# The output projection of a transformer block in four turns of 512 columns instead of eight units of 256

**Trace summary.** The page is one execution under the profiler, slowest core; times in us unless marked ns, Lnnn a source line. Parts: engine busy times, 40 slices in busy tenths (PEclk is TensorE's granted clock), DMA queues, the critical chain, the costliest instruction groups (busy, mean ns, idle before and its releaser), DMA issues.

```text
span 1870.8 us, 26110 instructions
## 1 busy us (share of the span) xinstructions
PE 1752.5 (94%) x9889; PEld 1061.9 (57%) x9889; DVE 764.6 (41%) x1438; ACT 411.3 (22%) x614; POOL 251.3 (13%) x125
## 2 busy tenths in 40 slices
PE   4589999999999999899799999999999999999995
PEld 0178888888899999799433333333333333333332
DVE  1033576676534433543553333333333333333334
ACT  1001111112332333333222122221212212122122
POOL 1000000000555555466000000000000000000000
PEclk8798999999999999899899999999999999999997
DMA  9986488778557775997799999999999999999994
GB/s 397 415 266 179 133 269 272 248 245 269 179 180 225 248 245 181 289 324 270 298 390 428 429 427 430 427 429 427 429 428 429 428 428 429 427 430 427 430 425 194
DMA packets 214259, 627.97 MB, mean 336 GB/s; under 512 B 8764, under 2 KB 184916, under 8 KB 185684
## 3 DMA queue, kind: packets, MB, share of 16 engines
q1 hardware_dynamic: 212272, 621.97, 86.2%
q10 hardware_dynamic: 1956, 5.60, 0.9%
HBM read 622.82 MB, written 2.10 MB: 334 GB/s over the span
## 4 chain that ended last, share of the span: by engine, by line
PE 63%; DMA 29%; DVE 4%; issue 1%; SPq 1%; ACT 0%; DVEq 0%; ACTq 0%
DMA weight_slots<-in_w_e_up 23%; PE bank_A L1212 16%; PE bank_A L854 12%; DMA weight_slots<-in_w_ada 6%; PE bank_L L1040 6%; PE bank_T L1195 5%; PE bank_A L1056 3%; PE bank_A L1057 3%; PE bank_A L1058 3%; PE bank_L L1158 2%; DVE ada_acc L1338 2%; PE bank_OM L1086 1%; PE bank_A L1097 1%; PE bank_T L1097 1%; PE bank_A L1098 1%
## 5 line engine op out<-in xcount | busy, mean ns | idle before, releaser
L1212 PE MATMUL bank_A<-weight_slots,region_m 128*64 128x512 f32 x2048 | 451.8, 594 | 15.9 <-DMA weight_slots<-in_w_e_up 14.5
L1212 PEld LDWEIGHTS bank_A<-weight_slots,region_m 128*64 128x64 f32 x2048 | 145.1, 137 | 302.0 <-issue 278.5
L854 PE MATMUL bank_A<-region_a,weight_slots 128*128 128x256 f32 (+1 forms) x1344 | 283.5, 372 | 2.3 <-DVE region_a L1370 2.2
L854 PEld LDWEIGHTS bank_A<-region_a,weight_slots 128*128 128x128 f32 x1344 | 249.9, 192 | 33.1 <-issue 6.6
L1195 PE MATMUL bank_T<-weight_slots,region_m 128*64 128x512 f32 x1024 | 232.3, 596 | 1.9 <-DVE region_m L1795 1.9
L1338 DVE SCALAR_TENSOR_TENSOR ada_acc<-weight_slots,c_T,ada_acc 128x256 f32<-128x256 f32 x360 | 188.7, 524 | 12.9
L1774 DVE TENSOR_TENSOR x_resid<-x_resid,bank_OM 128x512 f32<-128x512 f32 x126 | 81.0, 684 | 273.0 <-PE bank_OM L1182 273.0
L524 POOL TENSOR_TENSOR weights_low<-weight_slots,weights_high 128x1024 fp32r<-128x1024 f32 x64 | 159.7, 2506 | 194.6 <-ACT weights_high L678 192.8
L1056 PE MATMUL bank_A<-h_high,weights_high 128*128 128x256 f32 x512 | 148.7, 290 | 4.0 <-DVE h_low L1522 4.0
L1195 PEld LDWEIGHTS bank_T<-weight_slots,region_m 128*64 128x64 f32 x1024 | 70.7, 137 | 134.7 <-issue 132.6
L1058 PE MATMUL bank_A<-h_high,weights_low 128*128 128x256 f32 x512 | 145.9, 285 | 0.0
(11 more groups left out here) (317 smaller groups left out, 1873.6 us busy)
## 6 DMA issues: line engine op xcount, KB each, us to landing
weight_slots<-in_w_e_down SPq DMA_DIRECT2D x64, 2048.0 KB, 18.4
weight_slots<-in_w_e_gate SPq DMA_DIRECT2D x60, 2048.0 KB, 16.3
weight_slots<-in_w_e_up SPq DMA_DIRECT2D x60, 2048.0 KB, 20.7
weight_slots<-in_w_ada SPq DMA_DIRECT2D x48, 2048.0 KB, 11.5
weight_slots<-in_w_in SPq DMA_DIRECT2D x38, 2048.0 KB, 13.6
weight_slots<-in_w_o SPq DMA_DIRECT2D x8, 2048.0 KB, 9.4
weight_slots<-in_w_a_up SPq DMA_DIRECT2D x16, 512.0 KB, 4.4
weight_slots<-in_w_b_out SPq DMA_DIRECT2D x8, 1024.0 KB, 8.0
```

The costliest lines, as they stand in the source:

```text
L854: last = mm(bank[name][:, t0:S], w[:, k, j * P:(j + 1) * P], hT[:, k, t0:], start=(k == 0), stop=(k == KC - 1))
L1212: return [mm(A0[g * TILE:(g + 1) * TILE, :], hsel[:, ks % HC, ks // HC, :], w[:, g], start=(ks == 0), stop=(ks == KC - 1), skip_group_chec ...
```

**Old kernel.**

| | before |
|---|---|
| median of 3 runs | 1870.86 us (1870.11 to 1870.95) |
| the profiled execution's own time | 1872.57 us |
| its span | 1870.8 us |
| PE busy | 1752.5 us, 94% of the span |
| DVE, ACT, POOL busy | 764.6, 411.3, 251.3 us |
| the output stage, from the first product with `w_ada` to the last product with `w_o` | 776.7 to 891.1 us |
| first product of the first expert | 920.2 us |

**Task.**

```python
c_act = jax.nn.silu(c)
mod = (c_act @ w_ada[l] + b_ada[l])[:, None, :]
sh1, sc1, g1, sh2, sc2, g2 = jnp.split(mod, N_MOD, axis=-1)
h = _rmsnorm(x, g_norm_mix[l]) * (1.0 + sc1) + sh1
x = x + g1 * _hybrid_mixer(h, ...)          # ends in: return merged @ w_o
h = _rmsnorm(x, g_norm_ffn[l]) * (1.0 + sc2) + sh2
x = x + g2 * _hier_moe(h, ...)
...
D_MODEL = 2048; SEQ = 256; N_EXPERTS = 32; EXPERT_FF = 512; all float32
```

**Modification.** A slot of the output stage now holds eight of the sixteen row chunks of 512 columns instead of all sixteen of 256. The stage has four turns of 512 columns, each with all four slots: w0 and w1 hold the two halves of `w_o`, w3 and w2 those of `w_ada`. The high and low parts are made in pieces of two chunks by 512 columns, eight a turn, in the same ring of four places. Every product is 512 columns wide and fills a bank; there are 96 of them in a turn. PE waits for the low parts of `merged` by quarters, and no longer for the whole before the stage. The product with ones stands in the middle of a turn and is one of 512 columns. DVE's and ACT's operations on the output are 512 wide too, and there are half as many.

```diff
@@ -88,7 +88,7 @@
     ("main0", 1, dict(v=42)),
     ("mainv", 3, dict(v=72)),
     ("gate", 8, dict(w0=1, w1=1, w2=1, w3=1, A0=2, A1=2, L0=2, L1=2, M=1, sg0=2, sg1=2, acc=1, v=15)),
-    ("out", 4, dict(w0=1, w1=1, w2=1, w3=1, A0=1, A1=1, T0=1, T1=1, O=2, M=2, acc=2)),
+    ("out", 2, dict(w0=2, w1=2, w2=2, w3=2, A0=1, A1=1, T0=1, T1=1, O=2, M=2, acc=2)),
     ("shift", 1, dict(L0=1)),
     ("norm2", 1, dict(L0=1, L1=1, T0=1, T1=1, A0=1, A1=1, O=1, M=1, v=6)),
     ("route", 1, dict(L0=1, A0=1, A1=1, v=53)),
@@ -213,8 +213,8 @@
         yL = nc.alloc_sbuf_tensor_at("y_low", [P, 1024], F32R, offset=a_off + 4 * 3072)
         ringL = nc.alloc_sbuf_tensor_at("weights_low", [P, 4, HC, P], F32R, offset=slot_off[4])
         ringH = nc.alloc_sbuf_tensor_at("weights_high", [P, 4, HC, P], F32R, offset=slot_off[5])
-        quarterL = nc.alloc_sbuf_tensor_at("out_weights_low", [P, 4, QC, UNIT], F32R, offset=slot_off[4])
-        quarterH = nc.alloc_sbuf_tensor_at("out_weights_high", [P, 4, QC, UNIT], F32R, offset=slot_off[5])
+        quarterL = nc.alloc_sbuf_tensor_at("out_weights_low", [P, 4, 2, WIDE], F32R, offset=slot_off[4])
+        quarterH = nc.alloc_sbuf_tensor_at("out_weights_high", [P, 4, 2, WIDE], F32R, offset=slot_off[5])
         A2B = RB[:, 0:2048]
         b2c = modT[:, 0, :]
         xa = (RH[:, 2048:4096], RB[:, 2048:4096])
@@ -302,9 +302,9 @@
             j, b, x = m // 4, m // 2 % 2, m % 2
             return W[:, b, :].rearrange("p (k n) -> p k n", k=KC)[:, x * HC:(x + 1) * HC, j * P:(j + 1) * P]
 
-        def quarter(b, x):
-
-            return W[:, b, :].rearrange("p (k n) -> p k n", k=KC)[:, x * QC:(x + 1) * QC, :]
+        def two_chunks(x):
+
+            return W[:, x // 4, :].rearrange("p (k n) -> p k n", k=HC)[:, x % 4 * 2:x % 4 * 2 + 2, :]
 
         def turned_back(eng, copy, n, name):
 
@@ -395,9 +395,10 @@
                 at = sp.snap(i * UNIT + 4 * D)
                 claim("w2", "gate", i)
                 sp.dma_start(slot_view(2, KC), ada_v[:, :, bass.ds(at, UNIT)]).then_inc(slot_in["w2"], 16)
-            for n, src, col in ((0, o_v, 0), (3, ada_v, 5 * D), (1, o_v, UNIT)):
+            for n, src, col, half in ((0, o_v, 0, 0), (3, ada_v, 5 * D, 0), (1, o_v, 0, 1)):
                 claim(f"w{n}", "out")
-                sp.dma_start(slot_view(n, KC), src[:, :, col:col + UNIT]).then_inc(slot_in[f"w{n}"], 16)
+                sp.dma_start(slot_view(n, HC), src[:, half * HC:(half + 1) * HC, col:col + WIDE])\
+                    .then_inc(slot_in[f"w{n}"], 16)
 
             filled(sp, "A1", "gate", 7, 1)
             emptied(sp, "M", "out")
@@ -409,18 +410,20 @@
                              modrow[32 + j:33 + j, 512 * j:512 * j + 512].rearrange("o (p k) -> o p k", k=KC))\
                     .then_inc(b2_in, 16)
             claim("w2", "out")
-            sp.dma_start(slot_view(2, KC), ada_v[:, :, 5 * D + UNIT:5 * D + 2 * UNIT]).then_inc(slot_in["w2"], 16)
-
-            with sp.Fori(1, 4) as i:
-                for b in range(2):
-                    at = sp.snap(i * 512 + b * UNIT)
-                    claim(f"w{b}", "out", i)
-                    sp.dma_start(slot_view(b, KC), o_v[:, :, bass.ds(at, UNIT)])\
-                        .then_inc(slot_in[f"w{b}"], 16)
-                    at = sp.snap(i * 512 + 5 * D + b * UNIT)
-                    claim(f"w{3 - b}", "out", i)
-                    sp.dma_start(slot_view(3 - b, KC), ada_v[:, :, bass.ds(at, UNIT)])\
-                        .then_inc(slot_in[f"w{3 - b}"], 16)
+            sp.dma_start(slot_view(2, HC), ada_v[:, HC:, 5 * D:5 * D + WIDE]).then_inc(slot_in["w2"], 16)
+
+            def load_wide(i, u, at_o, at_ada):
+                for half in range(2):
+                    k = slice(half * HC, (half + 1) * HC)
+                    claim(f"w{half}", "out", i, u)
+                    sp.dma_start(slot_view(half, HC), o_v[:, k, at_o]).then_inc(slot_in[f"w{half}"], 16)
+                    claim(f"w{3 - half}", "out", i, u)
+                    sp.dma_start(slot_view(3 - half, HC), ada_v[:, k, at_ada]).then_inc(slot_in[f"w{3 - half}"], 16)
+
+            load_wide(0, 1, slice(WIDE, 2 * WIDE), slice(5 * D + WIDE, 5 * D + 2 * WIDE))
+            for u in range(2):
+                load_wide(1, u, slice((2 + u) * WIDE, (3 + u) * WIDE),
+                          slice(5 * D + (2 + u) * WIDE, 5 * D + (3 + u) * WIDE))
 
             def load_in(n, e, t, quarters):
                 claim(f"w{n}", "expert", t)
@@ -531,14 +534,13 @@
                 low(i)
 
             with pool.Fori(0, 4) as i:
-                for b in range(2):
-                    for x in range(4):
-                        n = 64 + 4 * b + x + 1
-                        pool.wait_ge(wH_ready, i * 8 + n)
-                        g.tensor_tensor(quarterL[:, x], quarter(b, x), quarterH[:, x].bitcast(F32), ALU.subtract)\
-                            .then_inc(wL_ready, 1)
-                    pool.wait_ge(wL_ready, i * 8 + n)
-                    pool.sem_inc(slot_free[f"w{b}"], 1)
+                for x in range(8):
+                    pool.wait_ge(wH_ready, i * 8 + 64 + x + 1)
+                    g.tensor_tensor(quarterL[:, x % 4], two_chunks(x), quarterH[:, x % 4].bitcast(F32), ALU.subtract)\
+                        .then_inc(wL_ready, 1)
+                    if x % 4 == 3:
+                        pool.wait_ge(wL_ready, i * 8 + 64 + x + 1)
+                        pool.sem_inc(slot_free[f"w{x // 4}"], 1)
 
             pool.wait_ge(full["T1"], before("T1", "shift"))
             g.memset(lgT, 0.0).then_inc(pairs_ready, 1)
@@ -718,45 +720,51 @@
             gates(7, more=False)
 
             act.dma_start(fgain, g_norm_ffn[0:1, :].to_broadcast([P, D])).then_inc(fgain_in, 16)
-            def quarter_high(i, b, x):
-
-                if x == 0:
-                    act.wait_ge(slot_in[f"w{b}"], landed(f"w{b}", "out", i))
-                a.activation(quarterH[:, x], quarter(b, x), ACT.Copy).then_inc(wH_ready, 1)
+            def high_chunks(i, u, x):
+
+                if x % 4 == 0:
+                    act.wait_ge(slot_in[f"w{x // 4}"], landed(f"w{x // 4}", "out", i, u))
+                a.activation(quarterH[:, x % 4], two_chunks(x), ACT.Copy).then_inc(wH_ready, 1)
 
 
             for q in range(4):
                 act.wait_ge(mT_ready, 4 * q + 4)
+                if q == 0:
+                    filled(act, "A1", "gate", 7, 1)
                 a.activation(mH[:, 4 * q:4 * q + 4, :], mT[:, 4 * q:4 * q + 4, :], ACT.Copy).then_inc(mH_ready, 1)
-            for x in range(4):
-                quarter_high(0, 0, x)
-
-            def out_unit(i, b, more=True):
-
-                filled(act, "O", "out", i, b)
-                act.sem_inc(slot_free[f"w{ADA_SLOT[b]}"], 1)
-                a.activation(acc[:, b, :], bank["O"][:, 0:UNIT], ACT.Copy).then_inc(acc_ready, 1)
-                if more:
-                    nxt = (i, 1) if b == 0 else (i + 1, 0)
+                high_chunks(0, 0, q)
+
+            def squares(i, u):
+
+                act.wait_ge(ssq_ready, i * 4 + 2 * u + 2)
+                for h, dst in enumerate((qs, cgT)):
+                    act.wait_ge(x2_ready, i * 4 + 2 * u + h + 1)
+                    a.activation(dst.rearrange("p a s -> p (a s)"), xr[:, h, bass.ds(i * 1024 + u * WIDE, WIDE)],
+                                 ACT.Square, accum_out=sq[:, h, bass.ds(i * 2 + u, 1)]).then_inc(ssq_ready, 1)
+
+            def out_turn(i, u, older=None, later=None):
+
+                filled(act, "O", "out", i, u)
+                act.sem_inc(slot_free["w2"], 1)
+                a.activation(acc.rearrange("p b n -> p (b n)"), bank["O"], ACT.Copy).then_inc(acc_ready, 1)
+                for x in range(4, 8):
+                    act.wait_ge(ring_used, i * 14 + 7 * u + 32 + x - 3)
+                    high_chunks(i, u, x)
+                    if x == 5 and older is not None:
+                        squares(*older)
+                if later is not None:
                     for x in range(4):
                         if x < 3:
-                            act.wait_ge(ring_used, i * 6 + 32 + 3 * b + x + 1)
+                            act.wait_ge(ring_used, i * 14 + 7 * u + 32 + x + 5)
                         else:
-                            filled(act, "AT"[b] + "1", "out", i)
-                        quarter_high(*nxt, x)
-
-                for h in range(HALVES):
-                    act.wait_ge(x2_ready, i * 4 + 2 * b + h + 1)
-                    a.activation((qs, cgT)[b][:, h, :], xr[:, h, bass.ds(i * 512 + b * UNIT, UNIT)], ACT.Square,
-                                 accum_out=sq[:, h, bass.ds(i * 2 + b, 1)]).then_inc(ssq_ready, 1)
-
-            with act.Fori(0, 3) as i:
-                act.wait_ge(ssq_ready, i * 4 + 2)
-                out_unit(i, 0)
-                out_unit(i, 1)
-            act.wait_ge(ssq_ready, 3 * 4 + 2)
-            out_unit(3, 0)
-            out_unit(3, 1, more=False)
```

(128 more changed lines are left out.)

**Predicted.** PE was taken to set the output stage's pace, 14.0 us per unit of 256 columns. The terms -9 + 12 + 6 + 2 - 0.5 gave about +10, shaded to +8.6 us: 1879.5 us, range 1873 to 1887.

**After the run.** The kernel now needs 1.4% more time.

The changed kernel takes 1898.63 us (median of 4 runs, 1895.21 to 1900.28) against 1870.9 us for the kernel before: a ratio of 1.0137, 95% interval 1.0125 to 1.015, so 1.4% slower. The profiled span grew from 1870.8 to 1898.5 us.

A forecast was written before the change was run, and what follows sets the result against it.

The forecast's parts named there:

- The late start: Stage start: turn 0 needs w2, issued behind twelve small spread transfers, so products start near 792.5 instead of 780.3, plus 12 us.
- The boundaries: Three boundaries between turns: w2's load stands behind w1's, landing near 29.5 when PE wants it at 27.4; plus 6 us.
- The gain of the wide products: Output stage's products: twice as wide, half as many, at 0.22 us each; 25.6 us a turn for 28.0, minus 9 us.
- The tail: Stage's end: DVE's and ACT's last operations are 512 wide, plus 2 us; the last product with ones gone, minus 0.5.
- -0.5: Stage's end: the last product with ones no longer stands there, minus 0.5 us.
- The rival that I named: Output stage: w2 lands early (788), products run at 0.213 us, no boundary waits; about 1868 us. Faster was given 0.08.

**Why the forecast had the right direction and too small a size.**

The forecast was slower by 8.6 us, 1873 to 1887 us, and the kernel became slower by 27.7 us. The main cause of the outcome: PE waits for the second half of w_ada, which is in slot w2, once at the stage's start and at each of the three boundaries between its four turns, because SP's queue issues that load behind something it does not need: at the start behind twelve small transfers that spread the modulation row, later behind the wait for slot w1. Issuing it first at the start gave back 9.4 us, issuing it before w1's in the later turns 15.7 us, and both together 29.3 us, to 1869.32 us, level with the kernel before (0.9993, 0.9982 to 1.0004). All that is left of the change comes to about nothing. With both loads moved, the first product with w_o starts 3.7 us later than before, the products up to the last one take 7.7 us less, the wait for the transposes is 1.8 us longer and the transposes take 1.7 us more: together the router's products start 0.5 us earlier (896.6 for 897.1).

Step by step:

- *The late start, forecast at +12 us: the second half of w_ada is issued behind the small transfers and turn 0 waits for it.* Right in mechanism and nearly in size. The load was issued at 781.9, behind the twelve spread transfers, and landed in 8.3 us (7.5 forecast); the first product with w_o started 13.5 us later. With only this load moved that product came 11.8 us earlier.
- *The boundaries, forecast at 2 us each, +6 in all: w2's load stands behind that of w1, which POOL frees late in a turn.* The mechanism was the right one, but this is the step that failed: its size was 16.5 us. PE waited 3.42, 3.26 and 3.10 us, 9.8 in all, and the clock, the next point, made up the rest. As to the wait: counted from where a turn's products with w_ada would have begun without it, 3.6 us ahead of its first product with w_o, SP issued w1's load 18.6 us into the turn (18 forecast), w2 landed 13.2 us behind that issue (11.5 forecast), and PE wanted it at 28.5 (27.4 forecast). The forecast had taken 10 us for the two loads at 428 GB/s, the rate of the expert stage, and 1.5 us of start-up. The two loads moved at 387 to 397 GB/s, which makes some 10.7 us for 4.2 MB; the start-up of 1.5 us is shown by no run, and what the trace leaves ahead of and behind the bytes is about 2.4. The Trainium skill's page "DMA: Bandwidth & Descriptors", section "Queues, rings and completion order", says that on each transfer engine descriptors are consumed in the order of the ring. The trace agrees: w1's load landed in 7.9 us and w2's, issued 0.4 us later, in 12.9.
- *The clock, missing from the forecast.* After the waits PE's granted clock was 0.55 of full, and 0.50 after the third, where it had been 1.00, and the second half of the products with w_ada took 3.36, 3.35 and 3.64 us where the first took 1.9. That is 4.6 us, and at the third boundary some 2 us of the products with w_o ran at 0.50 too. From the first product with w_o to the end of the last the changed kernel took 119.5 us, the one with both loads moved 103.0. So the three boundaries cost 16.5 us: 9.8 of waiting and 6.7 more, most of it the clock. The same happened behind the stage: PE was idle for 3.46 us while DVE did its last 512-wide operations, and the 32 transposes then took 6.1 us at a clock of 0.59, for 3.7 us at 1.00 before. The Trainium skill's page "TensorE: Matmul & The Clock Gate", section "HAM oscillation — how this bites in real kernels", tells of a kernel in which the wait for a load between groups of products throttles PE again and the next group starts cold. The trace agrees: the groups behind the three waits ran at 0.50 to 0.55.
- *The gain of the wide products, forecast at -9 us.* Too large. A product of 512 columns takes 0.227 us (0.22 forecast), two of 256 take 0.24, and a turn without waits is 26.4 us (25.6 forecast) for two units of 14.0. That is 6.3 us in four turns. From the first to the last product with w_o PE needs 103.0 us in the kernel with both loads moved, and 110.7 before, which is 7.7 less: 1.7 of that is the first products with w_ada, 3.6 us for a turn and 1.9 for a unit, which stand ahead of this count.
- *The tail, forecast at +1.5 us for the wider last operations of DVE and ACT.* From PE's last product with w_o to the first transpose it grew from 2.3 to 4.1 us, +1.8, nearly the forecast. With the slow transposes it was +4.2, of which 1.3 came back in a later product group of the router (5.09 us for 6.42, at a better clock).
- *The sum.* The forecast's own terms, -9, +12, +6, +2 and -0.5, make +10.5; it was taken down to +8.6 with no reason given, 1.9 us further from the result. And four turns at 2.4 us less are 9.6, not 9.

The sum by the trace: +13.5 at the start, +16.5 at the boundaries, -7.7 for the products without them, +1.8 and +2.4 behind the stage, -1.3 in the router, and 2.6 more up to the end of the kernel, of which 1.6 lie in the first two experts, where the granted clock fell to 0.72 for 6 us, and 1.0 at the very end; together, but for rounding, the 27.7 us by which the profiled span grew. What made those last 2.6 us was not tried.

The rival that I named, an end near 1868 us with w2 early and no waits at the boundaries, is close to what the kernel does once both loads are moved (1869.32). That needed another order of loads, and the closeness of the number is partly chance: w2 landed at 780.4 and not at 788, and the products took 0.227 us and not 0.213.

What the waiting for the low parts of merged by quarters is worth is not shown, for no run put the whole wait back. DVE made the last of the four at 781.0 in the changed kernel and at 776.3 before; beside POOL, which now starts 2.4 us earlier, they took 11.1 us and not 6.8. By then PE had long done the first half of turn 0's products with w_ada (770.2 to 772.1), which a whole wait at its old place would have held back. The first product with w_o came later than 781.0 in every kernel with the wide form (782.1 at the earliest), so it was not the low parts of merged that held it.

**What to carry to other kernels.**

When a tile is made wider by splitting its operand over more slots, list for each slot when it is free and when it is first read, and issue in the order of first reads; one queue that waits for the slot that is freed last delays every load behind it, also those whose slots have long been free. Count a wait of some three us on PE as that wait and the cold clock behind it (here 9.8 us of waiting cost 16.5), and look at the idle time that wider operations on other engines make at a stage's end. Here a gain of 6 to 8 us in the products was worth nothing until two loads were moved, and then it went into a later start and a longer tail.

**What the runs showed of the hardware.**

- PE's granted clock fell from 1.00 to 0.55 and 0.50 behind waits of only 3.1 to 3.4 us, in the middle of a stage that was otherwise full. I had expected so short a wait to cost its own length.
- A load from HBM into a slot in rows of 2 KB moved at about 387 GB/s in this stage, in rows of 1 KB at about 348 (the stage's slices of before), and the experts' loads, also in rows of 2 KB and more, at 428: the rate of another stage was some 10% too good for the estimate. What sets the three rates was not tried.
- DVE's add of 128x512 took 1.80 us while POOL subtracted (it began at 817.40, and ended 0.55 us after the subtraction that ran from 816.26 to 818.65) and 0.69 while it did not; at 256 columns the kernel before had shown the same (1.70 and 0.43).
